# Scores and output matrices folded ahead of the cross-attention, a ring of five hidden tiles, and down weights cast to bf16 in DRAM first

**Profile.** The page is one execution under the profiler, slowest core; times in us unless marked ns, Lnnn a source line. Parts: engine busy times, 40 slices in busy tenths (PEclk is TensorE's granted clock), DMA queues, the critical chain, the costliest instruction groups (busy, mean ns, idle before and its releaser), DMA issues.

```text
span 1312.9 us, 22245 instructions; the slowest of 8 cores (1305.8 to 1312.9 us)
## 1 busy us (share of the span) xinstructions
PE 1146.7 (87%) x8432; PEld 817.6 (62%) x8432; DVE 797.8 (61%) x1014; ACT 739.1 (56%) x1069; POOL 89.9 (7%) x129
## 2 busy tenths in 40 slices
PE   3577799999998887768799997979999999999995
PEld 1233344444444334446688876868888888888885
DVE  2789798988999878676555655224334343433432
ACT  3766688877878646876557675424233342423322
POOL 1001011111111210000000101000000000000000
PEclk9879898999999888899999998989999999999998
DMA  9555565325440622259749897961010101101000
GB/s 275 141 82 142 101 119 106 80 49 131 95 97 1 97 32 49 32 120 161 153 97 169 121 168 120 168 110 58 8 65 1 65 1 66 37 29 66 1 33 32
DMA packets 18504, 114.27 MB, mean 87 GB/s; under 512 B 2272, under 2 KB 2656, under 8 KB 11616
## 3 DMA queue, kind: packets, MB, share of 16 engines
q0 software_dynamic: 10944, 62.66, 30.8%
q1 hardware_dynamic: 7456, 50.19, 11.4%
HBM read 133.56 MB, written 33.55 MB: 127 GB/s over the span
## 4 chain that ended last, share of the span: by engine, by line
PE 54%; ACT 16%; DVE 13%; issue 10%; DMA 5%; POOL 1%; DVEq 0%; ACTq 0%; SPq 0%; POOLq 0%
ACT mem L988 14%; PE pmem L962 12%; PE pmem L947 10%; PE pmem L944 10%; PE pmem L586 7%; DVE mem L1390 4%; PE pmem L580 4%; DVE mem L1382 4%; DMA mem<-w_down 4%; PE pmem L697 3%; PE pmem L856 2%; ACT L988 2%; DVE mem L1467 2%; DVE mem L1386 1%; PE pmem L607 1%
## 5 line engine op out<-in xcount | busy, mean ns | idle before, releaser
L988 ACT ACTIVATE mem<-pmem 128x512 f32<-128x512 f32 (+7 forms) x258 | 186.2, 746 | 368.5 <-PE pmem L947 189.5
L1390 DVE SCALAR_TENSOR_TENSOR mem<-mem 128x512 f32<-128x512 f32 (+4 forms) x472 | 315.7, 737 | 56.6 <-ACT mem L988 49.6
L988 ACT ACTIVATE mem<-mem 128x512 f32<-128x512 f32 (+7 forms) x310 | 300.5, 1011 | 47.1 <-DVE mem L1390 22.6
L988 ACT ACTIVATE mem<-pmem,mem 128x256 f32<-128x256 f32 (+1 forms) x352 | 177.0, 580 | 93.4 <-PE pmem L607 42.1
L1382 DVE TENSOR_TENSOR mem<-mem,pmem 128x512 bf16<-128x512 f32 (+1 forms) x96 | 69.6, 731 | 200.4 <-ACT mem L988 199.2
L944 PE MATMUL pmem<-mem 128*128 128x256 bf16 x1408 | 182.5, 273 | 0.0
L947 PE MATMUL pmem<-mem 128*128 128x256 bf16 x1408 | 182.5, 273 | 0.0
L1382 DVE TENSOR_TENSOR mem<-mem 128x1024 f32<-128x1024 f32 (+3 forms) x85 | 140.4, 1667 | 65.1 <-ACT mem L988 63.5
L586 PE MATMUL pmem<-mem 128*128 128x512 bf16 x640 | 157.4, 403 | 16.2 <-DVE mem L1382 16.2
L962 PE MATMUL pmem<-mem 128*128 128x256 bf16 x1408 | 157.9, 274 | 7.4 <-DMA mem<-w_down 7.4
L962 PEld LDWEIGHTS pmem<-mem 128*128 128x128 bf16 x1408 | 138.6, 98 | 24.6 <-issue 7.7
(11 more groups left out here) (84 smaller groups left out, 852.5 us busy)
## 6 DMA issues: line engine op xcount, KB each, us to landing
h1d<-mem POOLq DMA_DIRECT2D x16, 1024.0 KB, 9.2
mem<-h1d SPq DMA_DIRECT2D x16, 1024.0 KB, 6.1
mem<-xs POOLq DMA_DIRECT2D x13, 1024.0 KB, 8.5
outp<-mem SPq DMA_DIRECT2D x16, 512.0 KB, 2.7
mem<-xs SPq DMA_DIRECT2D x6, 1024.0 KB, 22.0
mem<-w_uvg SPq DMA_DIRECT2D x3, 2048.0 KB, 12.1
mem<-w_gate POOLq DMA_DIRECT2D x8, 704.0 KB, 18.1
mem<-w_up POOLq DMA_DIRECT2D x8, 704.0 KB, 18.0
```

The lines of the kernel that those rows point to most:

```text
L988: return e.activation(out=out, in_=in_, func=func, **kw)
L1390: return e.scalar_tensor_tensor(out=out, in0=a, scalar=s, in1=b, op0=op0, op1=op1)
```

**Starting point.**

- median of 3 runs: 1314.96 us (1313.75 to 1316.02)
- profiled execution: 1314.45 us, span of its slowest core 1312.9 us
- PE, ACT, DVE, POOL busy: 87%, 56%, 61%, 7% of the span
- last steps of the mixer: about 500 to 627 us
- attention on PE: about 628 to 825 us
- SwiGLU: from about 825 us to the end
- PE busy, 900 to 1200 us: 300.0 us of 300.0
- chain at the change of stages: 47.01 us of w_down's transfer, from 825.48 us

**Task.**

```
# memory cross-attention: 4 heads of 256, 256 memory tokens m
q = rms_norm(h, n_pre_x) @ w_q;  k, v = split(rms_norm(m, n_mem) @ w_kv, 2)
p = softmax((q . k per head) / 16);  o = p @ v per head
h = h + rms_norm(o @ w_o, n_post_x)
# SwiGLU, 2816 wide
u = rms_norm(h, n_pre_ffn)
h = h + rms_norm((silu(u @ w_gate) * (u @ w_up)) @ w_down, n_post_ffn)
```

**Patch.** The matrices are folded once per launch. `smat` (M) is w_q transposed times the keys for each head, so that a tile's scores are x times M. `w_o` is overwritten in place by N, the values times w_o for each head, so that the output is P times N; Q, its copies, P times V and its copies are gone. M is made in eight units, and N in eight, in the last steps of the mixer. The norm of the tile is now a scale inside the exponential (and on the negated maximum); DVE casts the raw tile to bf16. Five buffers hold hidden tiles; DVE adds the result to them, and SyncE stores them plainly, in place of the accumulating transfer. The down weights are cast from DRAM to DRAM in four pieces in the last steps of the mixer, and loaded from there as bf16.

```diff
+    wdb_d = nc.dram_tensor("wdb", [2, 128, FH * D], BF16).ap()
-        units = [("Q", 0, 0), ("Q", 0, 1), ("S", 0, 0), ("S", 0, 1)]
+        units = [("S", 0, 0), ("S", 0, 1)]
         for i in range(NMT):
             if i + 1 < NMT:
-                units.append(("Q", i + 1, 0))
+                units.append(("S", i + 1, 0))
             units.append(("T", i, 0))
             if i + 1 < NMT:
-                units.append(("Q", i + 1, 1))
-            units += [("V", i, 0), ("V", i, 1), ("O", i, 0)]
-            ...
+                units.append(("S", i + 1, 1))
+            units += [("O", i, 0), ("O", i, 1)]
# the mixer's last units on PE
+        lun += [("Y", 4, 0), ("Y", 4, 1), ("Y", 5, 0), ("Y", 5, 1), ("M", 0, 0), ("M", 1, 0), ("Y", 6, 0), ("M", 2, 0),
+                ("M", 3, 0), ("Y", 6, 1), ("M", 4, 0), ("M", 5, 0), ("Y", 7, 0), ("N", 4, 0), ("N", 5, 0), ("Y", 7, 1),
+                ("M", 6, 0), ("M", 7, 0), ("N", 6, 0), ("N", 7, 0)]
# PE
+            def m_score(n):
...
+                for jj in range(4):
+                    for dd in range(2):
+                        ins = e.matmul(p[:, jj * 256:(jj + 1) * 256], lhsT=w_q[:, 2 * h + dd, (4 * q + jj) * 128:(4 * q + jj + 1) * 128],
+                                       rhs=kT[:, 2 * h + dd, :], start=(dd == 0), stop=(dd == 1))
+            def n_value(n):
...
                 for hf in range(2):
+                    for dd in range(2):
+                        ins = e.matmul(p[:, hf * 512:(hf + 1) * 512], lhsT=vT[:, 2 * h + dd, mc * 128:(mc + 1) * 128],
+                                       rhs=w_o[:, 2 * h + dd, hf * 512:(hf + 1) * 512], start=(dd == 0), stop=(dd == 1))
             def a_scores(i, b):
+                e.wait_ge(a_xn, i + 1)
+                for g in range(2):
+                    for k in range(KC):
+                        ins = e.matmul(p[:, g * 512:(g + 1) * 512].rearrange("p (h m) -> p h m", h=2),
+                                       lhsT=xn[i % 2][:, k, b * 128:(b + 1) * 128],
+                                       rhs=smat.rearrange("p (h k) m -> p h k m", h=4)[:, 2 * g:2 * g + 2, k, :],
+                                       start=(k == 0), stop=(k == KC - 1))
# DVE
+            def a_cast(i):
...
+                e.tensor_copy(out=flat(xn[i % 2]), in_=flat(xq[i % 5])).then_inc(a_xn, 1)
+            def a_res(i, hf):
...
+                TT(y, y, r, ALU.mult).then_inc(a_pm, 1)
+                e.wait_ge(a_pm, 2 * i + hf + 1)
+                TT(x, x, y, ALU.add).then_inc(a_h2, 1)
# GpSimd
+            def down_cast(n):
+
+                cols = (slice(0, 6 * D), slice(6 * D, FH * D))[n % 2]
+                e.dma_start(out=wdb_d[n // 2][:, cols], in_=w_down_d[n // 2][:, cols]).then_inc(c_wd, 16)
...
+                if 13 <= t:
+                    down_cast(t - 13)
...
+            e.dma_start(out=flat(w_q[:, 0:6, :]), in_=w_qt_d[:, 0:6 * D]).then_inc(c_wq, 16)
+            down_cast(3)
...
+            e.wait_ge(a_mm, upos[("S", NMT - 1, 1)] + 1)
+            e.wait_ge(c_wd, 64)
+            e.dma_start(out=flat(wd[:, 0:FH, :]), in_=wdb_d[0]).then_inc(f_w[4], 16)
+            e.wait_ge(a_mm, len(units))
+            e.wait_ge(h2s[3], 16)
+            e.dma_start(out=flat(wd[:, FH:FC, :]), in_=wdb_d[1]).then_inc(f_w[5], 16)
```

More of the change, by code:

```diff
@@ L74, in build_program @@
     w_out_d = din("w_out", [128, KC * D])
-    w_q_d = din("w_q", [128, KC * D])
+    w_qt_d = din("w_qt", [128, KC * D])
     w_kv_d = din("w_kv", [2, 128, KC * D])
@@ L390, in sync_prog @@
             e.wait_ge(l_gp, 2 * (NS - N_PRE))
-            for i in range(NMT):
+            for i in range(5):
                 if i == 2:
@@ L394, in sync_prog @@
                     e.wait_ge(o_yr, NS - N_PRE)
-                if i >= 3:
-                    e.wait_ge(a_xn, KC * (i - 2))
+                if i == 3:
+                    e.wait_ge(l_u, len(lun))
                 e.wait_ge(h1s[i % 3], 16 * (i // 3 + 1))
[L398 to L402, removed]
+                e.dma_start(out=flat(xq[i]), in_=h1d[i]).then_inc(a_x[i], 16)
+            for i in range(NMT):
+                e.wait_ge(a_h2, 2 * i + 2)
+                e.dma_start(out=h1d[i], in_=flat(xq[i % 5])).then_inc(h2s[i % 5], 16)
+                if i < 3:
+                    e.wait_ge(h2s[i], 16)
+                    e.wait_ge(h1s[(i + 5) % 3], 16 * ((i + 5) // 3 + 1))
+                    e.dma_start(out=flat(xq[i]), in_=h1d[i + 5]).then_inc(a_x[i], 16)
+                elif 4 <= i < 6:
+                    e.wait_ge(h2s[i % 5], 16 * (i // 5 + 1))
+                    e.dma_start(out=flat(h2t[i - 4]), in_=h1d[i - 4]).then_inc(f_x[i - 4], 16)
             for t in range(NFT):
@@ L515, in pool_prog @@
             e.wait_ge(l_gev, 2 * (NS - N_PRE))
-            e.dma_start(out=flat(w_q[:, 6:8, :]), in_=w_q_d[:, 6 * D:8 * D]).then_inc(c_wq, 16)
+            e.dma_start(out=flat(w_q[:, 6:8, :]), in_=w_qt_d[:, 6 * D:8 * D]).then_inc(c_wq, 16)
             h1_add(2)
@@ L526, in pool_prog @@
             e.wait_ge(h1s[2], 32)
-            for i in range(NMT):
-                n, q = i // 2, 4 * (i % 2)
+            for n in range(4):
                 dst, src = (wgH, w_gate_d)[0:2] if n % 2 == 0 else (wuH, w_up_d)
[L531 to L540, removed]
+                for k in range(0, KC, 2):
+                    if n >= 2:
+                        e.wait_ge(a_h2, 2 * (n - 2) + k // 2 + 1)
+                    e.dma_start(out=flat(dst[n // 2][:, k:k + 2, :]),
+                                in_=src[n // 2][:, k * half:(k + 2) * half]).then_inc(f_w[n], 16)
+            e.wait_ge(a_mm, upos[("S", NMT - 1, 1)] + 1)
[4 more added lines that the diff above has]
+            e.dma_start(out=flat(wd[:, FH:FC, :]), in_=wdb_d[1]).then_inc(f_w[5], 16)
         def pe_prog(e):
@@ L624, in k_keys, with k_values @@
                 ins.then_inc(l_u, 1)
-            def k_values(mc):
-                p = unit("K", 2 + mc, 0)
+            def k_values(u):
+                p = unit("K", 2 + u, 0)
                 e.wait_ge(c_wvv, 16)
+                for jj in range(4):
+                    dc = 4 * u + jj
+                    for k in range(KC):
+                        ins = e.matmul(p[:, jj * 256:(jj + 1) * 256], lhsT=wkv[:, k, dc * 128:(dc + 1) * 128], rhs=mn[:, k, :],
+                                       start=(k == 0), stop=(k == KC - 1))
+                ins.then_inc(l_u, 1)
+            def m_score(n):
+                h, q = n // 2, n % 2
+                p = unit("M", n, 0)
+                if n == 0:
+                    e.wait_ge(k_ev, 4)
+                if n in (0, 6):
+                    e.wait_ge(c_wq, 16 + 16 * (n // 6))
+                for jj in range(4):
+                    for dd in range(2):
+                        ins = e.matmul(p[:, jj * 256:(jj + 1) * 256], lhsT=w_q[:, 2 * h + dd, (4 * q + jj) * 128:(4 * q + jj + 1) * 128],
+                                       rhs=kT[:, 2 * h + dd, :], start=(dd == 0), stop=(dd == 1))
+                ins.then_inc(l_u, 1)
+            def n_value(n):
+                h, mc = n // 2, n % 2
+                p = unit("N", n, 0)
+                if n == 0:
+                    e.wait_ge(k_ev, 4)
+                if n in (0, 4):
+                    e.wait_ge(c_wo, 16 + 16 * (n // 4))
                 for hf in range(2):
-                    for k in range(KC):
-                        ins = e.matmul(p[:, hf * 512:(hf + 1) * 512], lhsT=mn[:, k, mc * 128:(mc + 1) * 128],
-                                       rhs=wkv[:, k, hf * 512:(hf + 1) * 512], start=(k == 0), stop=(k == KC - 1))
+                    for dd in range(2):
+                        ins = e.matmul(p[:, hf * 512:(hf + 1) * 512], lhsT=vT[:, 2 * h + dd, mc * 128:(mc + 1) * 128],
+                                       rhs=w_o[:, 2 * h + dd, hf * 512:(hf + 1) * 512], start=(dd == 0), stop=(dd == 1))
                 ins.then_inc(l_u, 1)
@@ L767, in pe_prog @@
                     k_values(kv(t) - 2)
-                if i is None and kv(t) is None and t >= 0:
+                if t == N_PRE:
+                    for n in range(4):
+                        n_value(n)
+                if i is None and kv(t) is None and t >= 0 and t != N_PRE:
                     busy(12)
@@ L778, in a_unit, with a_tstat @@
                 if n >= 3:
[L779 to L783, removed]
+                    e.wait_ge(*afree(units[n - 3]))
                 return pair[n % 3]
-            def a_pre(i):
+            def a_tstat(i):
                 e.wait_ge(a_sq, i + 1)
@@ L789, in a_pre, with a_fstat @@
                     e.wait_ge(a_ln, i)
-                ins = None
+                for b in range(2):
+                    for k in range(KC):
+                        ins = e.matmul(ps[6][:, b:b + 1], lhsT=sqa[:, k, b * 128:(b + 1) * 128], rhs=ones1024[:, 0:1],
+                                       start=(k == 0), stop=(k == KC - 1))
+                ins.then_inc(a_st, 1)
+            def a_fstat():
```

(156 more changed lines are left out.)

187 lines of the change are left out of this document (77 added, 110 removed).

**Effect.** Change in run time: -1.7%.

| | before | with the change |
|---|---|---|
| median (range), 4 runs each | 1315.49 us (1313.75 to 1316.78) | 1294.48 us (1291.21 to 1294.84) |
| ratio, 95% interval | | 0.9832 (0.982 to 0.9845) |
| span of the slowest core | 1312.9 us (core 3) | 1293.0 us (core 2) |
| spans of the eight cores | 1305.8 to 1312.9 us | 1279.0 to 1293.0 us |

What follows compares the result with a forecast made beforehand. The prediction took PE to set the attention's pace, with DVE and ACT close behind. Its sum was 1315 - 36 (attention tiles) + 6 (start of the attention) - 7 (down weights' wait) + 2 (casts) = 1280 us, between 1265 and 1298.

Steps and rivals of the forecast that it cites:

- the start of the attention: Before the attention: M and N, 7 us of PE each, mostly fill PE's gaps; with DVE's copies of M, 6 us charged.
- its 36 us: Attention: 4.5 us less a tile, over eight tiles 36 us off the kernel.
- The tile: Attention tile on PE: 17.7 us in place of 22.2, from 3.5 us less matmul time and about 1 us less gaps.
- DVE and ACT just behind PE: Attention tile: DVE and ACT each close behind PE, at an estimated 14 to 15 us.
- the gaps: Attention tile on PE: of some 2 us of gaps, about 1 us goes with the unit that waited for P times V's copies.
- filler: Mixer's last steps: 3.5 us of M's and N's PE time replaces filler matmuls; most of the rest falls into gaps.
- The wait for the down weights: Change of stages: PE's 7.4 us wait goes with loads at half the bytes, 7 us less.
- The casts' cost in the mixer: Mixer's last steps: casts add 11.5 MB read and 5.8 MB written, sharing DMA engines with x tiles and w_q; 2 us charged.
- the change of stages: After the attention: PE no longer waits for the down weights, 7 us less.

**Why the forecast had the direction and the range right, and its middle 14 us too low.**

The kernel went from 1315.5 to 1294.5 us; the forecast was 1280 with a range of 1265 to 1298. The main cause of the gain is the shorter attention tile, 16.5 us in place of 22.2 where nothing disturbs it. Three effects set what of it is left: making the folded matrices late costs 23 us, DMA contention takes 12 us back, and the casts of the down weights keep 14.5 us that would have gone the same way. The term that made the forecast too low is the start of the attention, 18 us later in place of 6. That the attention came near its 36 us in the mean of the cores is partly luck: the tile was forecast too long, and the stops, which weren't forecast, took back about as much.

- *The tile.* The forecast was 17.7 us a tile from a count of matmuls, with DVE and ACT just behind PE, at 14 to 15 us. Undisturbed tiles took 16.5 us. The product columns left out were priced rightly; but the gaps, of which about 1 us was to stay, shrank to some 0.3 us, and a tile's statistics, now 16 matmuls of one column, took 0.41 us in place of 0.87, which the forecast hadn't counted. DVE and ACT were not close behind: in three undisturbed tiles they were busy 10.7 and 11.7 us a tile. Eight tiles would have given about 45 us (8 x 5.7), not 36.
- *The attention as a whole* gave 28.4 us between the same marks in the slowest cores, and 34.4 in the mean of the eight. A step was missing here: the forecast looked at the DMA engines in the mixer, where the casts run, and not in the attention, where the DMA share was already 0.87 to 0.91 between 700 and 850 us of the profile before. The same gate and up weights now have to pass in 137 to 147 us in place of 175 to 176, eight of their 16 pieces at once. The tiles of the hidden state make as many trips as before, but with the ring of five the load into a freed buffer waits for the store out of it. The two took 18.19 and 15.54 us at the worst place, PE stopped 3.46 and 4.12 us, and the next 32 matmuls took 5.28 and 6.21 us in place of 3.66. With half of the gate and up weights left out the time fell by 11.6 us to 1282.9 (8.6 us in the mean of the cores), and these stops were gone. Releasing the weights evenly didn't help (1297.2 us): in the slowest core it moved the stops to the end of the attention, 10.10 us, and into the SwiGLU, 4.15 us. The Trainium skill, "DMA: Bandwidth & Descriptors", section "Issuing engines are not separate DMA queues", says that transfers started by ScalarE, SyncE or GpSimd run on the same 16 DMA engines and interleave. The trace agrees: on core 2, from 690 to 800 us, SyncE's transfers landed in a median of 12.2 us beside GpSimd's weights, and in 4.5 us with half of the weights left out.
- *The start of the attention* was charged 6 us, on the thought that M and N, 14 us of matmuls, fall into PE's gaps and DVE's spare time. It came 18.0 us later in the slowest cores, and 18.4 in the mean of the eight. This is the term that was mis-sized most, 12 of the 15 us that the forecast missed between these marks. The last eight units of M and four of N, which stand late in the mixer, are the main part: without these twelve the kernel took 1271.4 us, 23.1 us less than with the change; with their matmuls kept and only their copies left out, 1290.4 us. On core 3 they lengthen the stretch up to the first scores by 20.95 us. Their matmuls are 10.5 us of it, at 3.5 us for 32; waits are 7.9 us, most of them in front of a unit of 0.9 us, for ACT to copy out the long unit before it, up to 3.94 us; the rest is matmuls at the lower clock and small gaps. So the units didn't fill PE's gaps, they made new ones. DVE's copies of M take 13.3 us (eight of 1.66), not 10, but the copies of M and N together cost only 3 to 4 us of the time. The four early units of N cost 3.5 us or more (on core 3 the same output unit starts at 519.37 in place of 515.85 us, and at 512.51 where the kernel before has only the casts added), where the forecast had them replace filler for nothing. Against all this stands a shorter way into the first tile, worth an estimated 6 us: the twelve units move the first transposes by 21.2 us in the mean of the cores, 21.2 + 3.5 - 18.4 = 6.3.
- *The wait for the down weights*, 7.4 us, was forecast to go with loads at half the bytes, and it went: the casts alone took 7.8 us off the kernel before. In the changed kernel they are worth twice that, 14.5 us, but for another reason: with the float32 load back PE stopped 17.50 us, not for the weights (landed by 832 us, ahead of the down matmuls), but behind the store of a hidden tile, 25.54 us long beside that load, whose buffer ACT's first SiLU writes.
- *The casts' cost in the mixer* was charged 2 us. None shows: on core 3 PE runs within 0.4 us of the kernel before up to 485 us, with two casts done and a third under way, and with the casts alone added to the kernel before the first transposes start at 647.7 us in place of 647.3 in the mean of the cores. The forecast looked for them where the DMA share was 0.33 to 0.58; three of the four are issued ahead of that, from 401 to 482 us, where it was 0.24 to 0.32.

The sum as measured, between marks: +18.0 - 28.4 - 8.7 - 0.9 = -20.0 us on the slowest cores, where +6 - 36 - 7 + 2 = -35 was forecast: 12.0 us too little was charged at the start and 7.6 too much taken off for the attention, while the change of stages gave 2.6 us more than the 7 and the casts none of the 2 that they were charged. In the mean of the cores the first two are +18.4 and -34.4. The cores now differ by 14 us (1279.0 to 1293.0; before, 7), and the metric takes the slowest, most of that from how long each core's stops are. What isn't settled: how much of the 23 us another place for the same matmuls would save, since no run put them elsewhere; and what the ring of five alone is worth, or costs by making loads wait for stores, which wasn't tried.

**What to carry to other kernels.**

When a stage is made shorter, price its DMA traffic again over the new length, with every load and store that the compute waits for beside the bulk weights. Here spreading the bulk traffic evenly only moved the stops, and fewer bytes removed them. Short matmul units put between long ones in a rotation of few PSUM buffers cost their matmuls and the copy-out of the long unit that they no longer hide; look also at what stands ahead of that copy in its engine's order. And the store of a buffer can be the wait that ends last, when the next stage's scratch space lies over it.

**What the runs showed of the hardware.**

- Stores and loads of 1 MB on SyncE's queue landed in 3.8 to 9.6 us (median 4.5) with half of the gate and up weights left out, and in 4.7 to 20.2 us (median 12.2) beside all of them, loads with a cast from GpSimd (core 2, 690 to 800 us). The longest store, beside the down weights' float32 load, took 25.54 us.
- A stop of PE can cost more than its length: after 3.46 us the next 32 matmuls took 5.28 us in place of 3.66, after 4.12 us 6.21, and after 10.10 us a group of eight took 1.86 in place of 1.03. The last is the lower of the clock's two levels, 1.2 in place of 2.4 GHz, throughout, the others for a part of the 32. Not every stop did it: on core 3, after 3.33 us, the next 16 matmuls of 512 columns took 3.62 us, as in full flow. With no stop of over 1 us (half the traffic, core 2, 700 to 750 us) the granted clock was 1.00, with the change 0.97.
- The two loads of half the down weights each landed in a median of 10.6 us from bf16 and of 22.9 us from float32 with a cast. A cast of a quarter of them from DRAM to DRAM took 15 to 23 us on core 3.
